# Unequal groups of token blocks in a two-layer hybrid trunk with gathered experts

**Trace summary.** One profiled execution on the slowest core, in us unless ns is written; L12 is line 12 of the kernel. 1 busy time (PEld: TensorE's weight loads), 2 busy tenths in 40 slices (PEclk: granted clock), 3 DMA queues, 4 the chain that ended last, 5 costly groups with the idle time before them and its releaser, 6 DMA issues.

```text
span 3528.3 us, 30404 instructions
## 1 busy us (share of the span) xinstructions
PE 2716.7 (77%) x9120; PEld 1580.5 (45%) x9120; DVE 2349.5 (67%) x5335; ACT 766.9 (22%) x1848; POOL 2310.9 (65%) x2059
## 2 busy tenths in 40 slices
PE   8887089889886688779886679888987666666666
PEld 7676066556442256546442257556542222222222
DVE  1328876785789576686788576785789555555554
ACT  2521113441111123332111213432111111011111
POOL 0000376776777776676787776776777777777776
PEclk9879599889999999789999999989999987888889
DMA  5112499999999999999999999999999999999999
GB/s 187 48 48 96 158 395 410 346 319 388 379 355 358 397 391 411 337 320 400 403 372 355 366 374 411 345 329 362 391 358 359 369 376 358 370 376 367 371 367 339
DMA packets 311313, 1187.53 MB, mean 337 GB/s; under 512 B 34544, under 2 KB 34544, under 8 KB 298352
## 3 DMA queue, kind: packets, MB, share of 16 engines
q0 software_dynamic: 294912, 1073.87, 80.5%
q1 hardware_dynamic: 16240, 111.72, 8.2%
HBM read 1183.36 MB, written 2.10 MB: 336 GB/s over the span
## 4 chain that ended last, share of the span: by engine, by line
POOL 39%; PE 24%; issue 13%; DMA 11%; DVE 5%; another core or an unknown queue 1%; ACT 1%; POOLq 0%; ACTq 0%; DVEq 0%
POOL v_rows L1468 20%; POOL u_rows L1455 19%; PE acc L741 11%; DMA v_rows<-expert_v,idx 10%; PE bank L457 4%; PE bank L448 4%; DVE arena L1030 1%; PE bank L620 1%; PE bank L439 1%; DVE u_rows L1393 1%; DVE X L1410 0%; DVE arena L1288 0%; PE bank L540 0%; DVE arena L1280 0%
## 5 line engine op out<-in xcount | busy, mean ns | idle before, releaser
L741 PE MATMUL acc<-v_rows,diag 128*128 128x512 f32 x2988 | 1581.4, 666 | 669.0 <-DMA v_rows<-expert_v,idx 578.3
L1393 DVE CUSTOM_DVE_ANT_0 u_rows<-u_rows,h 128x1024 f32<-128x1024 f32 x1024 | 1245.6, 1223 | 679.0 <-DMA u_rows<-expert_u,idx 589.9
L1455 POOL DMA_INDIRECT u_rows<-expert_u,idx x1024 | 1134.0, 1107 | 695.3 <-DVE idx L1357 348.9
L1468 POOL DMA_INDIRECT v_rows<-expert_v,idx x1024 | 1174.1, 1147 | 463.7 <-issue 284.8
L741 PEld LDWEIGHTS acc<-v_rows,diag 128*128 128x128 f32 x2988 | 578.4, 209 | 1499.4 <-issue 1377.0
L1021 ACT ACTIVATE diag<-consts,wgt 128x128 f32<-128x128 f32 x747 | 284.5, 397 | 1187.1 <-PE acc L741 620.3
L448 PE MATMUL bank<-HT,w_ring 128*128 128x256 f32 x1792 | 409.4, 384 | 14.5 <-DVE HT L1030 14.5
L1410 DVE SCALAR_TENSOR_TENSOR X<-v_rows,wgt,X 128x1024 f32<-128x1024 f32 x277 | 355.9, 1285 | 74.5 <-DMA v_rows<-expert_v,idx 56.0
L448 PEld LDWEIGHTS bank<-HT,w_ring 128*128 128x128 f32 x1792 | 344.3, 193 | 97.6 <-issue 54.0
L457 PE MATMUL bank<-w_ring,HT 128*128 128x256 f32 (+1 forms) x1280 | 277.6, 374 | 2.3 <-issue 2.2
L457 PEld LDWEIGHTS bank<-w_ring,HT 128*128 128x128 f32 x1280 | 238.8, 193 | 55.6 <-issue 26.3
(11 more groups left out here) (185 smaller groups left out, 1883.3 us busy)
## 6 DMA issues: line engine op xcount, KB each, us to landing
w_ring<-weights SPq DMA_DIRECT2D x100, 1024.0 KB
u_rows<-expert_u,idx POOLq DMA_INDIRECT x1024
v_rows<-expert_v,idx POOLq DMA_INDIRECT x1024
X<-in_x SPq DMA_DIRECT2D x2, 1024.0 KB, 6.4
out<-X SPq DMA_DIRECT2D x4, 512.0 KB, 2.6
n2w_wide<-parameters SPq DMA_DIRECT2D x2, 512.0 KB
params<-parameters SPq DMA_DIRECT2D x2, 412.0 KB
consts<-constants SPq DMA_DIRECT2D x1, 749.5 KB, 6.3
```

Source lines behind the costliest of these rows:

```text
L741: last = T.matmul(acc[:, at_h], diag[:, i % DIAG_RING], v_rows[:, t % V_RING, at_h], start=(at_t == 0), stop=(t == max(q for q in range(t ...
L1393: made(V.tensor_tensor_reduce(out=rows_u, in0=rows_u, in1=h2[:], scale=1.0, scalar=0.0, op0=ALU.mult, op1=ALU.add, accum_out=dots[:, b % 2 ...
L1455: pool.indirect_dma_start(out=u_rows[:, s % U_RING, :], out_offset=None, in_=u_dram, in_offset=bass.IndirectOffsetOnAxis(ap=idx[:, (n - 1) ...
L1468: pool.indirect_dma_start(out=v_rows[:, t % V_RING, :], out_offset=None, in_=v_dram, in_offset=bass.IndirectOffsetOnAxis(ap=idx[:, t // PE ...
```

**Timings so far.**

| | us |
|---|---|
| median of 3 runs | 3519.51 |
| lowest, highest | 3517.32, 3541.84 |
| the profiled execution | 3530.1 |
| its span | 3528.3 |
| TensorE busy | 2716.7 (77%) |
| VectorE busy | 2349.5 (67%) |
| GpSimd busy | 2310.9 (65%) |
| gather queue's packets, share of 16 DMA engines | 80.5% |

**Reference program.**

```python
for l in range(DEPTH):                       # 2
    h = rms_norm(x, norm1_w[l])
    z, xbc, dt_raw, sb_qkv, nsa_q, nsa_kv, nsa_gate = jnp.split(h @ w_in[l], IN_SPLITS, axis=-1)
    mixed = concat([y_ssd, y_sb, y_nsa]) @ w_out[l]      # three causal mixers
    x = x + mixed
    x = x + peer_ffn(rms_norm(x, norm2_w[l]), ...)

def peer_ffn(h, w_q, sub_keys, u_tab, v_tab):
    # 8 heads: top 16 of 128 keys twice, top 16 of their 256 sums -> 128 experts a token
    u, v = u_tab[eidx], v_tab[eidx]                      # rows of 1024 floats
    a = gelu(einsum('thkd,td->thk', u, h))
    return einsum('thkd,thk->td', v, g * a)
```

**Modification.** The pairs become a list of groups (layer, first block, number of blocks). Layer 0 runs as block 0, blocks 1 and 2, block 3; layer 1 keeps its two pairs. So there are five steps: a trunk of one block alone; a trunk of two blocks beside 128 slots; of one block beside 256; of two beside 128; of two beside 256; and the last 256 slots alone. All sizes that were a pair's are the group's (`nb` blocks, first block `f`, `W = nb * P` columns). The phases of a trunk still begin 22 slots after the start of the step before it and end 3 slots ahead of its end; 53% of these slots are for the part before routing. Where a trunk has more blocks than the step beside it, VectorE sums three of four rows of v in that part, instead of one of two. The weights are read once for each step.

```diff
-PAIRS = BLOCKS // 2
-STEPS = DEPTH * PAIRS
-PAIR = 2 * P
-PER_STEP = 2 * SLOTS
-GATHERS = STEPS * PER_STEP
+GROUPS = [(0, 0, 1), (0, 1, 2), (0, 3, 1), (1, 0, 2), (1, 2, 2)]
+STEPS = len(GROUPS)
+MOST = 2 * P
+GATHERS = SLOTS * sum(nb for _, _, nb in GROUPS)
+
+START = [SLOTS * sum(nb for _, _, nb in GROUPS[:n]) for n in range(STEPS + 1)]
+STEP_OF = [n for n, (_, _, nb) in enumerate(GROUPS) for _ in range(nb * SLOTS)]
...
-TRUNK_AT, ROUTE_AT, DONE_AT = LAG + 2, 146, PER_STEP - 3
+def beside(n):
+
+    lo, hi = START[n - 1] + LAG + 2, START[n] - 3
+    return lo, lo + (hi - lo) * 53 // 100, hi
...
-    step, slot = divmod(t, PER_STEP)
-    if step == STEPS - 1:
+    n = STEP_OF[min(t + LAG, GATHERS - 1)] + 1
+    if n == STEPS:
         return t % 4 == 3
-    return t % 2 == 1 if TRUNK_AT <= slot + LAG < ROUTE_AT else t % 16 == 15
+    lo, route, _ = beside(n)
+    if not lo <= t + LAG < route:
+        return t % 16 == 15
+    return t % 4 != 0 if START[n + 1] - START[n] > START[n] - START[n - 1] else t % 2 == 1
...
-def slots():
-
-    work = np.array([max(cost) + .5 for _, *cost in PHASES])
-    at, out = ORDER["r0"], []
-    for part, lo, hi in ((work[:at], TRUNK_AT, ROUTE_AT), (work[at:], ROUTE_AT, DONE_AT)):
+def slots(n):
+
+    work = np.array([max(cost) + .5 for _, *cost in PHASES[n]])
+    lo, route, hi = beside(n)
+    at, out = ORDER[n]["r0"], []
+    for part, lo, hi in ((work[:at], lo, route), (work[at:], route, hi)):
         out += list(lo + (np.cumsum(part) - part) / part.sum() * (hi - lo))
     return np.array(out)
...
-            for n in range(STEPS):
+            for n, (l, f, nb) in enumerate(GROUPS):
                 for i in range(W_SLOTS):
...
-                    sy.dma_start(w_ring[:, at_n % W_RING], w_dram[n // PAIRS, i]).then_inc(sig(f"w_in{at_n % W_RING}"), 16)
+                    sy.dma_start(w_ring[:, at_n % W_RING], w_dram[l, i]).then_inc(sig(f"w_in{at_n % W_RING}"), 16)
```

More of the change, by code:

```diff
@@ L138, in weight_slots, with units, slot_of, slot_end @@
     return out.reshape(DEPTH, W_SLOTS, P, KT * 256)
[L143 to L152, removed]
+def units(nb):
+    by_block = [b for b in range(nb)]
+    return ([("f", m) for m in range(8)] + [("z", b, i) for i in range(2) for b in by_block] + [("f", m) for m in range(8, 12)]
+            + [("sv", b) for b in by_block] + [("kv", b) for b in by_block] + [("na", b, i) for i in range(2) for b in by_block])
+def slot_of(what, *at):
+    if what == "f":
+        return at[0] // 2 if at[0] < 8 else S_SBQ + (at[0] - 8) // 2
+    return {"z": S_Z, "sv": S_VB, "kv": S_VB + 1, "na": S_NA}[what] + (at[1] if len(at) > 1 else 0)
+def slot_end(nb):
+    b = nb - 1
+    return (["f1", "f3", "f5", "f7", f"z{b}0", f"z{b}1", "f9", "f11", f"sv{b}", f"kv{b}", f"na{b}0", f"na{b}1", "cv"]
+            + [f"o{q}{b}" for q in range(4)] + [f"q{2 * h + 1}" for h in range(PEER_H)])
+def phases(nb):
     head = [("n1a", 0, .3), ("n1b", 0, 0), ("n1c", 0, .3), ("n1t0", 1.8, 0), ("n1t1", 1.8, 0), ("n1e0", 0, 1.3), ("n1e1", 0, 1.3)]
@@ L169, in phases @@
              ("ca", 0, 0), ("cx1", 0, 1.2), ("cp", .3, 0), ("ce", 0, 0), ("oc", .9, 0), ("og", 0, .7)]
-    att = [(f"t{k}", 2.5 if k < 8 else 3.5, .7) for k in range(ATT + 5)]
+    att = [(f"t{k}", 2.5 if k < 8 else 3.5, .7) for k in range(8 * nb + 5)]
     att[13:13] = [("nc0", 0, 2), ("nd0", 0, 0), ("ng0", 0, 0)]
@@ L173, in phases @@
     tail = [("mt0", 1.8, 0), ("mt1", 1.8, 0), ("me0", 0, 1.3), ("me1", 0, 1.3)]
-    for j in range(9):
-        tail += [(f"o{j}", 3.45 * (j < 8), .4 * (j > 0))]
+    for j in range(4 * nb + 1):
+        tail += [(f"o{j}", 3.45 * (j < 4 * nb), .4 * (j > 0))]
     tail += [("n2a", 0, 0), ("n2c", 0, 0), ("n2t0", 1.8, 0), ("n2t1", 1.8, 0), ("n2e0", 0, 1.3), ("n2e1", 0, 1.3)]
@@ L181, in phases @@
     tail += [("g0", 0, .4), ("g1", 0, 0), ("g2", 0, 1.2)]
[L182 to L187, removed]
-def slots():
-    work = np.array([max(cost) + .5 for _, *cost in PHASES])
-    at, out = ORDER["r0"], []
-    for part, lo, hi in ((work[:at], TRUNK_AT, ROUTE_AT), (work[at:], ROUTE_AT, DONE_AT)):
+    every = head + middle + cmp_ + att + tail
+    if nb == 2:
+        return every
+    of_block = ("n1t", "n1e", "xt", "xe", "xp", "dl", "cb", "de", "dm", "yp", "ya", "ys", "nt", "ne", "nc", "nd", "ng", "mt", "me", "n2t", "n2e")
+    return [(x, pe / 2, dve / 2) for x, pe, dve in every if not (x[:3] in of_block and x[3:4] == "1" or x[:2] in of_block and x[2:3] == "1")]
+PHASES = [phases(nb) for _, _, nb in GROUPS]
+ORDER = [{name: i for i, (name, *_) in enumerate(p)} for p in PHASES]
+assert all(len(o) == len(p) for o, p in zip(ORDER, PHASES))
+def slots(n):
[3 more added lines that the diff above has]
+    for part, lo, hi in ((work[:at], lo, route), (work[at:], route, hi)):
         out += list(lo + (np.cumsum(part) - part) / part.sum() * (hi - lo))
     return np.array(out)
[L199 to L205, removed]
+SLOT_OF = [None] + [slots(n) for n in range(1, STEPS)]
+PER = dict(carry=1, conv=8, xbc=8, dtp=1, dt_log=1, dtA=1, acs=1, ed=1, sb_ln=4, softplus=4, sqq=1, rsq=1, sqc=1, rsc=1, roped=1, sgate=1,
+           cmp_z=1, k2=1, cmp_e=1, cmp_p=1, rs5=1, top=16, g_sub=1, g_exp=1, gate=1, idx=1)
+PER_BLOCK = dict(diag1=1, x_dt=1, x_dec=1, xskip=1, y=1, diag2=1, diag3=1, diag4=1, diag5=1, row_max=8, att_o=8, nsa_y=1, h2=1)
 def trunk(nc, x_dram, const_dram, param_dram, w_dram, u_dram, v_dram, out_dram):
@@ L356, in nth @@
         def nth(n, name, k):
-            return n * PER[name] + k
+            return sum(PER.get(name, 0) + nb * PER_BLOCK.get(name, 0) for _, _, nb in GROUPS[:n]) + k
         class InOrder:
@@ L397, in trunk, with wide, col_of, banked @@
         quarter = [slice(b * 256, (b + 1) * 256) for b in range(4)]
[L399 to L408, removed]
+        def wide(n, kb):
+            _, f, nb = GROUPS[n]
+            return min(nb, f + nb - kb) * P
+        def col_of(n, kb):
+            return kb // 2 * 512 + kb % 2 * GROUPS[n][2] * P
+        def banked(n):
+            _, f, nb = GROUPS[n]
+            return [[(kb, col_of(n, kb) - col_of(n, lo), wide(n, kb)) for kb in range(lo, min(lo + 2, f + nb))] for lo in range(0, f + nb, 2)]
         def before(v):
             return v - VECTOR_SUMS[v], VECTOR_SUMS[v]
+        def tails(n):
+            return sum(f + nb < BLOCKS for _, f, nb in GROUPS[:n + 1])
         def phase_after(n, slot):
-            return int((SLOT_OF <= slot - (n - 1) * PER_STEP).sum()) - 1
+            return int((SLOT_OF[n] <= slot).sum()) - 1
         def tensor_tracks(pe, n):
-            l, p = divmod(n, PAIRS)
-            here = [blk[2 * p + b] for b in range(2)]
+            l, f, nb = GROUPS[n]
+            W = nb * P
             def cols(i):
@@ L460, in head @@
             def head():
-                for b in range(2):
+                for b in range(nb):
                     yield f"n1t{b}"
@@ L555, in stick_r @@
             def stick_r():
[L556 to L557 removed]
+                last_kb = f + nb - 1
                 for h in range(SB_H):
@@ L603, in keys @@
                     full(last, f"{n}.nt{b}")
-                out = take(pe, f"{n}.kc", "ne1")
-                for b in range(2):
+                out = take(pe, f"{n}.kc", f"ne{nb - 1}")
+                for b in range(nb):
                     last = T.transpose(out[:, blk[b]], nA[:, b, 0:128], ident)
@@ L675, in attention @@
                         wait_freed(pe, f"{n}.s{j}")
-                        for kb in range(2 * p + j // (2 * NSA_H) + 1):
+                        for kb in range(f + j // (2 * NSA_H) + 1):
                             last = T.transpose(out[:, blk[kb]], probs[j % 2][:, blk[kb]], ident)
                         full(last, f"{n}.p{j}")
-                    if 0 <= k - 5 < ATT:
+                    if 0 <= k - 5 < 8 * nb:
                         j = k - 5
@@ L701, in out_ @@
                     tokens(f"o{q}{b}", b, S_OUT + q, f"o{j + 1}")
-                for b in range(2):
+                for b in range(nb):
                     yield f"n2t{b}"
-                    turned("n", b, X[:, 2 * p + b], lambda k: ("diag5", 0), "n2e")
+                    turned("n", b, X[:, f + b], lambda k: ("diag5", 0), "n2e")
                 for k in range(2 * PEER_H + 2):
@@ L724, in tensor_program @@
         def tensor_program(pe):
-            run = Phases(tensor_tracks(pe, 0))
-            run.upto(len(PHASES) - 1)
+            run = Phases(0, tensor_tracks(pe, 0))
+            run.all()
             for s in range(GATHERS + LAG):
-                n = s // PER_STEP + 1
-                if s % PER_STEP == 0 and n < STEPS:
-                    run = Phases(tensor_tracks(pe, n))
+                m = STEP_OF[min(s, GATHERS - 1)]
+                n = m + 1
+                if s == START[m] and n < STEPS:
+                    run = Phases(n, tensor_tracks(pe, n))
                 t = s - LAG
@@ L853, in ssd @@
                 yield "y2"
-                act.wait_ge(sig("y"), nth(n, "y", 2))
```

(69 more changed lines are left out.)

421 lines of the change are left out of this document (220 added, 201 removed).

**Estimate beforehand.** DMA was taken to bound the kernel once gathers run. 3520 - 173 (opening) + 50 (fifth weight pass) + 240 (two short steps) gave about 3637 us; predicted 3635 us, range 3500 to 3730.

**Effect.** Slower: a run takes 4.8% more time than it did.

The changed kernel took 3694.18 us (median of 10 runs) against 3519.99 us for the kernel before in the same runs: a ratio of 1.0485, 95% interval 1.0454 to 1.0516. It is slower by 174 us. The profiled execution has a span of 3707.6 us, 179.3 us over the span before.

A forecast was written before the change was run, and what follows sets the result against it.

The forecast's parts named there:

- That DMA is the bound once the gathers run: Whole kernel once gathers run: DMA bounds it, its share 0.96 to 0.98 with and without a trunk beside it.
- That the overlap could be so good that DMA still sets the short steps (3397 us): Two 128-slot steps: DMA still sets them, leaving 3520 - 173 + 50, about 3397 us; faster by over 1% had chance 0.17.
- Start 64, before routing 290, routing 200, in all 555 us for a short step: Two-block trunk beside 128 slots: about 555 us, 135 over DMA's 420; taken as 120 each, plus 240 us.
- That VectorE's dot products lengthen routing from 133 to 200 us: Routing in each short step: 49 dot products of 1.3 us on VectorE lengthen 133 to about 200 us.
- That TensorE's slots, and waits behind VectorE, lengthen the part before routing by 27 us (263 to 290): Short steps up to routing: some 14 TensorE slots of 2.1 us and waits behind VectorE make 263 about 290 us.
- The opening at 225 us: Opening trunk, now one block alone: 225 us for 398, minus 173; attention, token products and routing halve or better.
- The fifth pass at 50 us: One more pass over the weights, beside gathers: plus 50 us.
- the long steps: Steps with 256 slots: stay DMA-bound, with no term of their own in the sum.

**Why the prediction was right.**

The forecast was 3635 us, slower, in a range of 3500 to 3730; the time was 3694 us, slower by 174 us. The direction and its reason held; the sum was 59 us short, and one of its parts came out by two errors that cancel.

**The main cause.** A trunk of two blocks does not fit beside 128 slots of gathers. Alone, before, it needs 385 us; beside the slots its first product comes 64 us after the start of the step, and it shares its engines, which makes the 385 us into 493. The two such steps took 539.6 and 557.2 us, with DMA busy for only 0.78 and 0.81 of them. The same 128 slots with a trunk of one block beside them took 410.8 us at the place of the first (DMA share 0.95) and, in a kernel with one block in every step, 433.1 us at the place of the second (0.97). Against that, the two steps lose 129 + 124 = 253 us, while the shorter opening gives 153. With only one of the two short steps given a trunk of two blocks, and the same number of steps and the same traffic, the kernel took 3605.9 us, 1.024 of the time before instead of 1.0485.

**That DMA is the bound once the gathers run: right,** wherever the trunk has 256 slots. These steps show shares of 0.94 to 1.00, before and after. The Trainium skill, in "DMA: Bandwidth & Descriptors", section "Issuing engines are not separate DMA queues", says that transfers started by different engines run on the same 16 DMA engines and interleave. This case agrees: with a trunk of one block beside each block's gathers, and so eight passes over the weights, the steps took 407 to 456 us where a block alone takes 383 (765.9 / 2).

**That the overlap could be so good that DMA still sets the short steps (3397 us): it did not happen.** Even with the arithmetic on the gathered rows cut to a fraction, the short steps took 511 and 506 us.

**Start 64, before routing 290, routing 200, in all 555 us for a short step, of which 540 were taken (120 over a DMA bound of 420): right in the whole.** Measured were 539.6 and 557.2 us. The parts, cut at the trunk's first TensorE product and at the first product of routing, were 43 + 300 + 197 in the first and 64 + 296 + 197 in the second; the first begins sooner because no row of v is fetched in its first 20 slots. That the middle one agrees with 290 is luck. The 263 us from which the 290 was made count the trunk's norm, which in the short step falls in the 64: the trunk's first work comes after 52 us, and from there to routing it is 308 us, not 290.

**That VectorE's dot products lengthen routing from 133 to 200 us: right in size, half right in cause.** The lone trunk's routing was 135 us by the trace; beside the slots it took 197. With the dot products cut to an eighth it took 165, with all arithmetic on the rows cut 154, and then DMA was busy for 0.94 of it. So about 43 of the 62 us over the lone trunk are arithmetic, most of that VectorE's dot products; behind it stands the DMA.

**That TensorE's slots, and waits behind VectorE, lengthen the part before routing by 27 us (263 to 290): right in kind, too small.** From its first product on, the lone trunk needs 250 us for this part, with TensorE busy for 222. In the second short step it took 296, 46 more: 32 us are sums of v (29 were put), 24 us more idle time of TensorE (52 against 28), and the trunk's own products were 10 us shorter (212). With the sums cut to a quarter of their columns the part was only 18 us shorter: the sums took 20 us less and the idle time 12, but the trunk's own products took 14 us more, at a granted clock of 0.79 instead of 0.83. With all arithmetic on the rows cut, 34 of the 46 us remained, 20 of them idle time of TensorE, of which rows that came late account for 1.5. That VectorE is what TensorE waits for in the rest, by the order of rows and trunk in their queues, is not shown; it stays open.

**The opening at 225 us: too low by 20.** It took 245.2. The 128-column products did halve (14.53 us for 128 of them against 27.86 for as many of 256 columns), better than I had put, and routing nearly did (73 us against 135). The part ahead of routing fell only from 263.5 to 172.3. What did not halve is the idle time: TensorE's busy time in the opening fell from 290 to 162 us, to 56%, but the time in which it was not busy only from 108 to 83 us, to 76%.

**The fifth pass at 50 us: right.** Where DMA is the bound, the two places of 128 slots take 410.8 + 433.1 us with a pass beside each, against 788 us (2364.0 / 3) for a step of 256 slots with one pass: 56 us. In the kernel with eight passes, the four extra ones cost 335 us, 84 each.

So the sum, from the profiled executions, is minus 153, plus 56, plus 253, and plus 24 for the long steps and the last 256 slots, in all the 179 us between the two spans; the forecast was minus 173, plus 50, plus 240. The term that is off most is the opening (20 us); the short steps add 13 and the pass 6. The 24 us were put at nothing; single runs of one kernel differ by as much (3674 to 3712 us for the changed one).

**That the step's length is start plus trunk** was shown apart: with the trunks of two blocks placed from slot 2 instead of 22, the second short step began its trunk after 16 us instead of 64, the parts of the trunk kept their sum (492 us against 493), and the kernel took 1.0272 of the time before, instead of 1.0485. In the first the start fell from 43 to 5 us and the parts grew by 11.

**Not tried:** another split than 53% of the slots for the part before routing, and another share of the sums of v between VectorE and TensorE in the short steps.

**What to carry to other kernels.**

When one stage runs beside another, compare the length of the stage alone, plus the time before it can begin, with the time of the transfers beside it, and then add what the two take from each other: here 64 + 385 us stood against 411 to 433, and became 557. Shares of busy time over the whole span do not show that a stage is too long for its partner. A shorter opening is gained once, and it must be paid back in every stage where the ratio of the two is upset. Splitting more finely to restore the ratio has its own price, here the weights: with eight passes instead of four the kernel took 3705 us although no step was overloaded.

**What was not expected of the hardware.**

With weights and gathers together the DMA engines moved up to 384 GB/s over a whole window of 371 us, against 366 for the gathers alone. The Trainium skill, in "DMA: Bandwidth & Descriptors", section "Where 436 GB/s comes from", gives about 358 GB/s for each core, a stack's bandwidth shared by two, as the limit that binds for transfers from HBM to SBUF; the measurement, with a kernel on one core, is 7% above it.

Cutting nearly all arithmetic on the gathered rows in a step whose engines looked busy (TensorE 449 of 557 us, VectorE 394) shortened it by only 51 us. While less was asked of TensorE its mean granted clock in the step fell too, from 0.86 to 0.80; these are means over its two levels, 1.2 and 2.4 GHz. What a cut on TensorE gives can so be lost on its other products: with only its sums of v narrowed, the part before routing of the first short step had 21 us less of sums and 18 us more of the trunk's own products, at 0.80 instead of 0.87.
